# Prefetch hints for the backward jumps of the long loops, in a one-core hybrid encoder block

**Profiler page.** The page is one execution under the profiler, slowest core; times in us unless marked ns, Lnnn a source line. Parts: engine busy times, 40 slices in busy tenths (PEclk is TensorE's granted clock), DMA queues, the critical chain, the costliest instruction groups (busy, mean ns, idle before and its releaser), DMA issues.

```text
span 2833.5 us, 56630 instructions
## 1 busy us (share of the span) xinstructions
PE 2768.9 (98%) x20657; PEld 2658.9 (94%) x20657; DVE 1619.6 (57%) x3055; ACT 1424.1 (50%) x2344; POOL 0.2 (0%) x4
## 2 busy tenths in 40 slices
PE   7999999999999999999999999999999999999997
PEld 7999899899898999999999999999999999988886
DVE  6547666767776765455554545454545444565554
ACT  5546555555564555554544444444444444454454
POOL 0000000000000000000000000000000000000000
PEclk9999999999999999999999999999999999999999
DMA  6665555555555555556556565656565656576665
GB/s 208 183 188 169 157 165 164 159 165 161 165 171 160 171 167 170 160 160 176 172 179 186 179 179 179 182 176 181 178 185 176 183 173 185 181 228 207 216 204 189
DMA packets 258696, 505.42 MB, mean 178 GB/s; under 512 B 15568, under 2 KB 15776, under 8 KB 258080
## 3 DMA queue, kind: packets, MB, share of 16 engines
q1 hardware_dynamic: 258464, 502.05, 59.2%
HBM read 497.80 MB, written 4.19 MB: 177 GB/s over the span
## 4 chain that ended last, share of the span: by engine, by line
PE 92%; DVE 4%; issue 2%; ACT 1%; DMA 0%; SPq 0%; ACTq 0%; DVEq 0%
PE acc L369 23%; PE acc L371 23%; PE acc L370 23%; PE acc L383 6%; PE acc L384 6%; PE acc L385 6%; DVE w_lo L778 1%; PE lev L394 1%; DVE lev_m L849 1%; DVE at_m L856 1%; PE lev L396 0%; ACT w_hi L556 0%; DMA sink<-in_attn_sinks_dram 0%; ACT sq_x L635 0%; PE mis L422 0%
## 5 line engine op out<-in xcount | busy, mean ns | idle before, releaser
L778 DVE TENSOR_TENSOR w_lo<-raw,w_hi 128x512 fp32r<-128x512 f32 x1856 | 1264.5, 689 | 1009.6 <-ACT w_hi L556 1006.7
L556 ACT ACTIVATE w_hi<-raw 128x512 fp32r<-128x512 f32 x1856 | 1150.2, 629 | 1173.4 <-PE acc L371 920.7
L369 PE MATMUL acc<-h_hi,w_hi 128*128 128x256 f32 x4736 | 1359.8, 287 | 26.7 <-DVE w_lo L778 20.4
L371 PE MATMUL acc<-h_hi,w_lo 128*128 128x256 f32 x4736 | 1344.5, 284 | 0.0
L370 PE MATMUL acc<-h_lo,w_hi 128*128 128x256 f32 x4736 | 1344.1, 284 | 0.0
L369 PEld LDWEIGHTS acc<-h_hi,w_hi 128*128 128x128 f32 x4736 | 912.8, 193 | 34.5 <-DVE w_lo L778 30.0
L370 PEld LDWEIGHTS acc<-h_lo,w_hi 128*128 128x128 f32 x4736 | 912.9, 193 | 0.5
L371 PEld LDWEIGHTS acc<-h_hi,w_lo 128*128 128x128 f32 x4736 | 912.5, 193 | 0.0
L383 PE MATMUL acc<-w_hi,h_hi 128*128 128x512 f32 x832 | 327.1, 393 | 2.6 <-DVE w_lo L778 2.6
L385 PE MATMUL acc<-w_lo,h_hi 128*128 128x512 f32 x832 | 324.0, 389 | 0.0
L384 PE MATMUL acc<-w_hi,h_lo 128*128 128x512 f32 x832 | 323.9, 389 | 0.0
(11 more groups left out here) (159 smaller groups left out, 1438.9 us busy)
## 6 DMA issues: line engine op xcount, KB each, us to landing
raw<-in_w_in_dram SPq DMA_DIRECT2D x672, 512.0 KB, 3.7
raw<-in_w_out_dram SPq DMA_DIRECT2D x128, 512.0 KB, 3.7
raw<-in_w_up_attn_dram SPq DMA_DIRECT2D x64, 512.0 KB, 3.6
raw<-in_w_up_hgrn_dram SPq DMA_DIRECT2D x64, 512.0 KB, 3.6
xr<-in_x_dram SPq DMA_DIRECT2D x8, 512.0 KB, 4.5
x_in<-in_x_dram SPq DMA_DIRECT2D x3, 1024.0 KB, 7.9
out_dram<-xr SPq DMA_DIRECT2D x6, 512.0 KB, 4.8
fgain<-in_final_norm_gain_dram SPq DMA_DIRECT2D x8, 256.0 KB, 5.5
```

Source lines behind the costliest of these rows:

```text
L369: nc.tensor.matmul(o, w_hi[:, s, cols], r_hi[:, kt, :], start=first, stop=False)
L371: m = nc.tensor.matmul(o, w_lo[:, s, cols], r_hi[:, kt, :], start=False, stop=last and c % 2 == 1)
L556: nc.scalar.activation(w_hi[:, k % RING, :], raw[:, (k // 2) % RING, k % 2, :], ACT.Copy).then_inc(hi_ready, 1)
L778: nc.vector.tensor_tensor(w_lo[:, k % RING, :], raw[:, (k // 2) % RING, k % 2, :], w_hi[:, k % RING, :].bitcast(F32), ALU.subtract).then_i ...
```

**Starting point.**

| | before |
|---|---|
| median of 3 runs | 2833.3 us |
| span of the profiled execution | 2833.5 us |
| TensorE matmuls busy | 2768.9 us (98%) |
| VectorE busy | 1619.6 us (57%) |
| ScalarE busy | 1424.1 us (50%) |
| mean HBM traffic over the span | 177 GB/s |
| chain that ended last | PE 92%, DVE 4%, issue 2%, ACT 1% |

**Task.**

```python
h = rmsnorm(x, norm_gain[l])
proj = jnp.einsum('bsd,dn->bsn', h, w_in[l])
qa, ka, va, za, qb, fb, ib, zb, ga, gb = jnp.split(proj, SPLIT_POINTS, axis=-1)
a = window_sink_attention(qa, ka, va, attn_sinks[l]) * jax.nn.silu(za)   # 16 heads, 4 KV heads
ob = hgrn2_chunkwise(qb, fb, ib, lower_bounds[l])                        # 16 heads of 128
ob = ob * lax.rsqrt(jnp.mean(ob * ob, axis=-1, keepdims=True) + EPS)
...
b = ob.astype(x.dtype) * jax.nn.silu(zb)
y = (jax.nn.sigmoid(ga) * jnp.einsum('bsc,cd->bsd', a, w_up_attn[l])
     + jax.nn.sigmoid(gb) * jnp.einsum('bsc,cd->bsd', b, w_up_hgrn[l]))
x = x + jnp.einsum('bsd,de->bse', y, w_out[l])
...
return rmsnorm(x, final_norm_gain)
```

**Modification.** A helper `hinted` opens the same loop on the same engine with `hint_back_edge=True`. [...] All twelve long loops get it: four each on TensorE, ScalarE and VectorE. The loops of the DMA-issuing SyncE stay as they are, and so does every computing instruction and every wait.

```diff
@@ -278,6 +278,10 @@
+        def hinted(engine, end):
+
+            return nc.Fori(1, end, engines=(engine.engine,), hint_back_edge=True)
+
@@ -484,7 +488,7 @@
-            with pe.Fori(1, GROUPS) as g:
+            with hinted(pe, GROUPS) as g:
                 hgrn_group(count(0, 4 * KT, g), g, count(-GH, GH, g), True)
@@ -529,7 +533,7 @@
-            with pe.Fori(1, NB) as j:
+            with hinted(pe, NB) as j:
                 merge(count(N_AT, N_GATE, j), j, False)
@@ -541,7 +545,7 @@
-            with pe.Fori(1, NB // 2) as m:
+            with hinted(pe, NB // 2) as m:
                 project(count(N_MERGE, 2 * KT, m), [(res_done, m * 4 - 2), (res_done, m * 4)], False)
...
@@ -678,7 +682,7 @@
-            with act.Fori(1, GROUPS) as g:
+            with hinted(act, GROUPS) as g:
                 hgrn_group(count(0, 4 * KT, g), count(-GH, GH, g), g, (g % 2) * 4, ((g + 1) % 2) * 4, True)
...
@@ -1001,7 +1005,7 @@
-            with dve.Fori(1, GROUPS) as g:
+            with hinted(dve, GROUPS) as g:
                 hgrn_group(count(0, 4 * KT, g), count(-GH, GH, g), g, ((g + 1) % 2) * 4, True)
...
```

More of the change, by code:

```diff
@@ L734, in _ @@
             merge(count(N_AT), 0, True)
-            with act.Fori(1, NB) as j:
+            with hinted(act, NB) as j:
                 merge(count(N_AT, N_GATE, j), j, False)
@@ L758, in _ @@
             project(count(N_MERGE), True, count(0))
-            with act.Fori(1, NB // 2) as m:
+            with hinted(act, NB // 2) as m:
                 project(count(N_MERGE, 2 * KT, m), False, count(0, 2, m))
@@ L1049, in _ @@
             merge(count(N_AT), 0, True)
-            with dve.Fori(1, NB) as j:
+            with hinted(dve, NB) as j:
                 merge(count(N_AT, N_GATE, j), j, False)
@@ L1090, in _ @@
             project(count(N_MERGE), True, count(0))
-            with dve.Fori(1, NB // 2) as m:
+            with hinted(dve, NB // 2) as m:
                 project(count(N_MERGE, 2 * KT, m), False, count(0, 2, m))
```

**Predicted.** TensorE, busy 98% of the span, was taken to bound the kernel. From 2833.3 us, 23.1 for holes and 2.2 for half clock came off and 7.3 for exits was added: about 2815 us, range 2807 to 2830.

**Outcome.** Run time went down by 1.1%.

The kernel with the hints takes 2802.43 us (median of 4 runs, 2800.59 to 2803.57) against 2833.24 us before (2833.03 to 2836.78): ratio 0.9889, 95% interval 0.9875 to 0.9903, 30.8 us less.

What follows compares the result with a forecast made beforehand.

Steps and rivals of the forecast that it cites:

- all ten holes would close: TensorE at the backward jumps of the HGRN, attention and merge loops: ten standstills (20.4 and 2.7 us) vanish, giving back 23.1 us.
- both TensorE and ScalarE needed the hint at the HGRN jumps: At the two HGRN loop jumps (TensorE hole 2.69 us at the first): both engines need their backward jump announced.
- The half clock: TensorE behind the first attention hole: closing the hole also gives back time at reduced clock, counted once at 2.2 us.
- The charge at the exits: Last round of each loop, jump hinted but not taken: late code fetch costs one hole at three exits, 7.3 us.

**Why the forecast had the right cause and too small a gain.**

**What the change did.** The forecast was 2815 us, with a range of 2807 to 2830; the kernel took 2802.4 us. The main cause of the 30.8 us gained is TensorE's own backward jump. Without a hint TensorE stood still for 1.9 to 2.7 us at each of ten jumps (two in the HGRN loop, two in the attention loop, six in the merge loop), while its code was fetched. With hints on TensorE's four loops alone the kernel took 2807.86 us against 2834.63; with hints on ScalarE and VectorE alone it took 2835.02, and all ten holes stayed. The traces show the fetch: the first matmul behind each of the ten holes came 1.6 to 1.8 us after a 16 KiB packet of code had landed on DMA queue q8. With hints on TensorE that queue carried 154 packets (2.52 MB) in every kernel, without them 179 (2.93 MB). Of the 25 that are saved, 18 lie in the attention loop, whose second and third rounds fetched nothing on q8 any more, where the kernel before had fetched 17 packets. So there the hint did more than start a fetch early: with no packet fetched, the rounds ran on code that was still held. Why an unannounced jump fetches it anew, no run shows.

**That all ten holes would close: right.** It was priced at 23.1 us, their length in the trace. When the n-th matmul of one trace is set against the n-th of the other, a closed hole gave back 0.25 us more than its length even where the clock had stayed full (2.4 us for a hole of 2.14). Over ten jumps that is 2.5 us missed. Of each 0.25 us, 0.16 is the overlap that the trace shows between matmuls in uninterrupted work, which a hole's length leaves out.

**That both TensorE and ScalarE needed the hint at the HGRN jumps: right.** With TensorE's hints alone, ScalarE still stood there for 4.37 and 3.93 us and two holes of 2.46 and 2.02 us were left. With ScalarE's and VectorE's alone, TensorE's own holes were 3.41 and 2.85 us. Each fetch hid behind the other: of the 8.7 us that the full change gained at these two jumps, TensorE's hints alone gained 2.3 us, most of it because one stretch at half clock fell away, and the hints of the other two engines alone gained nothing. Without its hint VectorE comes late too, but the ring let only 0.5 and 0.6 us of that through to TensorE.

**The half clock: right that closing the hole gives it back, priced at a fifth; this term of the sum missed by most.** It was counted once, at 2.2 us, behind the first attention hole, and at nothing behind the other nine, for which the forecast gave no reason. The granted clock had fallen to 0.50 of full speed behind six of the ten holes, for 3.4 us behind five of them (both HGRN ones, the second attention one and two of the merge) and for 6.8 us behind the first attention one. Closing those six holes gave back 10.1 us on top of their lengths and the 0.25 us each: five times 1.5 us and once 2.7. After the change, with no hole at any jump, the granted clock is 1.00 from 23 to 2787 us. The profile's row of tenths in 40 slices showed only nines for the clock, since a stretch of a few microseconds vanishes in a slice of 70; asking for the clock behind each hole would have shown the other five.

**The charge at the exits: wrong.** The forecast let the hint of a last round, whose jump isn't taken, cost one hole at each of three exits, 7.3 us. No run shows that term: after the change TensorE has no wait at any exit, and ScalarE goes on after the HGRN exit as before (0.40 us of idle in front of its first rounding there, in both traces). The one loss found is 0.9 us on TensorE, some 20 us behind the merge exit. Without this charge the forecast would have been 2808 us, inside its own range and still above the result: the half clock was needed to get below it.

**The sum.** In profiled spans: 23.0 of holes, 2.5 beside them, 10.1 of clock, 0.9 lost, 0.1 gained at start and tail, 34.8 us where the forecast had 23.1 + 2.2 - 7.3 = 18. The medians show 30.8; the split among the terms is that of the two profiled executions. So the direction and the place were right, and three terms were off in the same direction: the clock by 7.9 us, the exits by 6.4, the holes by 2.5. Together they put the time below the range.

**What was ruled out.** With a satisfied wait in the place of each hint the kernel took 2836.16 us (ratio 1.0007, 0.9997 to 1.0017), so a shift of the code by one instruction per round does nothing. That ScalarE and VectorE coming late makes the holes is ruled out for the attention and the merge loop: with hints on TensorE alone those eight are gone.

**What to carry to other kernels.**

Look for idle TensorE at the first matmul of each round of a long unrolled loop. If every round shows one, hint the backward jumps of all engines that stand still there: at the HGRN jumps the fetches of two engines hid behind each other (holes of 2.46 and 2.02 us were left with TensorE's hints alone, of 3.41 and 2.85 us with the other engines' alone). A hole of 2 us on the bounding engine can be worth 4 (the last merge hole: 2.29 and 4.0 us): read the granted clock behind each one in a narrow window, not in the page's slices. The releaser named in front of such a hole can be an engine that was in time, as VectorE was at the hole of 2.85 us: its `w_lo` had ended by 626.62 us, and the matmul started at 629.46.

**What the runs showed that was not expected.**

**Size of the round.** By the records in the trace, a TensorE round of 835 instructions (projection) showed no hole; rounds of 1717 (attention), 2404 (merge) and 3137 (HGRN) did. ScalarE paid 3.9 to 4.4 us with an HGRN round of 341 and nothing visible with rounds of 154 to 209; VectorE was late with 560 and not with 149 to 203. No run varied the size alone. With the hint the attention rounds of 1717 fetched no code from the second on (no packet on q8), so a round of that size was still held.

**A late charge on ScalarE.** The three kernels with hints on ScalarE, and no other, show two stretches of issue on it, some 30 us behind the attention exit and some 20 behind the merge exit. After the full change:

```profile
1349.68 0.63 ACT L560 ACTIVATE w_hi<-raw 128x512 fp32r<-128x512 f32 x1 [1.76 <-issue]
...
2452.51 0.63 ACT L560 ACTIVATE w_hi<-raw 128x512 fp32r<-128x512 f32 x1 [3.10 <-issue]
```

Only the one of 3.10 us reached TensorE, as 0.9 us; the other one here and those of 1.7 to 2.1 us in the other two kernels were hidden. Code was fetched in both stretches (one packet on queue q14 in the first, three in the second; with hints on ScalarE that queue carried 42 packets over the run, without them 53). Whether the hint of the last round brings these fetches about was not tried, and neither was leaving the hint off ScalarE's attention and merge loops, which had shown no hole of their own.

**Not every hole lowers the clock.** Holes of 1.88 and 2.29 us had half clock behind them, holes of 2.14, 2.06, 2.24 and 2.07 us in the same loop had not. Nor is it the same holes each time: with a satisfied wait in the place of each hint, the first attention hole of 2.74 us had none behind it, and in the kernel before that of 2.66 us had the longest. What decides is open.
